# A decoder block on eight cores: output weights loaded into halo buffers as these come free, bias tiles read backwards, the last norm beside its products, heads overlapped

## The chip, the cores and the metric

The kernel runs on the 8 NeuronCores of one Trainium2 chip, four cores on each of two dies. All cores run the same program on their own slice of the sequence, without talking to each other. The metric is device time: microseconds from the first to the last instruction of the slowest core, plus what lies around it. Lower is better. The engines of a core work in parallel and wait for each other through semaphores: TensorE (PE, matrix products), VectorE (DVE), ScalarE (ACT), GpSimd (POOL) and SyncE (SP). In this kernel POOL and SP do nothing but issue transfers (DMAs). POOL's transfers read float32 weights from HBM and write them to SBUF as bfloat16; SP's move data without a cast.

## What is computed

One layer of a decoder: three kinds of head groups side by side on one input projection, an output projection with a residual and a layer norm, and a SwiGLU feed-forward with a residual and a layer norm.

```python
hcat = x @ w_in                       # (B,S,4608): q_d, k_d, v_d, u_sg, v_sg, q_m
for window, dilation in ((128, 1), (512, 4), (2048, 16)):   # 8 heads of 128
    scores = q·k of keys t - dilation*j, j = 0..128, times 128**-0.5, + rel_bias[t5_bucket(dilation*j)]
    o, lse = softmax(scores) @ v, log of the denominator
o_dil = sum of the three o, weighted by softmax of the three lse
o_sg  = gelu(u) * (tril(w_s) @ layer_norm(gelu(v)) + b)     # inside chunks of 128 tokens
o_mem = softmax(q_m @ k_mem) @ v_mem                         # 256 memory tokens, 4 heads
x = layer_norm(ALPHA * x + concat(o_dil, o_sg, o_mem) @ w_out)
x = layer_norm(ALPHA * x + (silu(x @ w_gate) * (x @ w_up)) @ w_down)
```

The model width is 2048, the feed-forward width 5632, the batch 2 of 4096 tokens. Each core computes 1024 tokens of its own and keys and values for a halo of 2048 tokens before them.

## The kernel before

The program is written as one list of operations for each engine, in the order of the code; each operation names the buffers that it reads and writes, and a small scheduler turns these names into semaphore waits. So the order on an engine is the order of the code, and an operation that waits holds up all that is behind it on its engine. `S.alias(old, new)` says that a new buffer lies on the bytes of old ones: whoever writes the new one first waits for all uses of the old ones.

The stages, with the time in which they lie in the profiled execution:

- 0 to 80 us: the gating projections. `xTo` (own tokens) and the weights arrive; `vg_group(pi, t)` makes the gate input of token tile t from weight ring 2 or 3. Between the two rows of groups a small product of `relrep` and `ohs` makes the table `gsb` of bias values, which goes to HBM as `gtab` (24 rows of 384 float32).
- 80 to 313 us: values of own and halo tokens (`v_group`), each tile stored to HBM (`vd`) through 12 staging buffers `vst`, keys and values of the memory, queries of the memory heads. In this stage ACT issues one transfer of 4.6 MB, `tz`, which spreads `gtab` out so that a skewed read gives each bias tile.
- 313 to 661 us: the eight dilated heads. A head has 12 units (four of dilation 1, four of dilation 4, four of dilation 16) and some heads a memory unit. `plan_S` of a unit makes scores on PE, adds the bias tile (T1, T4 or T16h and T16o) on DVE and takes the exponential on ACT; `plan_PV` multiplies by the values and adds into `acc`. A `Stream` of other products fills PE between them: the query and key projections of the next head, in head 7 the first column block of the output projection (`wo0_group`, weights `woc0`, residual `xc0`). At a head's end ACT makes the reciprocal of the denominators in `acc`, and `head_norm` on DVE writes the head's output to `ocatT`. SP loads values (`Vt`, in three parts for the three dilations) and bias tiles of head h+1 when the units of head h have used theirs.
- 661 to 790 us: output projection, column blocks 1 to 3 (`wo_mm(t)`: `c0_part`, three groups) and first layer norm (`ln1_A`, `ln1_B` on DVE), with transposes of the normed rows (`tr1_tile`).
- 770 to 1400 us: gate and up products (`gu_unit(f, tb)`), 44 blocks f in two halves tb of the tokens. Half 0 needs token tiles 0 to 3, half 1 tiles 4 to 7.
- 1400 to 1727 us: down products in eight column blocks of 256, second layer norm, output.

The output weights `woc0` to `woc3` lie on the bytes of the halo input `xTh0` to `xTh3`, so that none could be loaded before the last head's key products over the halo were done; `woc1` to `woc3` wait besides for `Vt16` and `xc0` of head 7.

## Time and profile before

| | |
|---|---|
| Median of 3 runs (lowest, highest) | 1744.18 us (1721.1, 1748.15) |
| The profiled execution | 1728.3 us |
| its span on the slowest core, core 1 | 1726.7 us |
| spans of the other cores | 1716.8 to 1722.2 us |
| mean granted TensorE clock, all cores | 0.980 to 0.982 |
| PE busy, DVE busy, ACT busy | 94%, 29%, 16% of the span |

The eight cores do the same work and end within 10 us of each other. 1.6 us of the profiled execution's time lie outside the span. The runs shown differ by 27 us among themselves, and the profiled one lies in the lower part of them.

### The profile page before, as it was taken

What the parts mean: (1) busy time and instruction counts of PE and PEld (TensorE: products, weight loads), DVE (VectorE), ACT (ScalarE), POOL (GpSimd) and SP (SyncE); (2) the same over time, 40 slices, a digit from 0 to 9 for tenths busy, and PEclk for the clock granted to TensorE, in tenths of its full rate; (3) what the DMA queues carried; (4) which work ended last, traced back from release to release, by engine and by line L of the source; (5) the groups of instructions that cost most, each with busy time, mean ns of one, the idle gap of its engine ahead of it and who ended that gap; (6) DMA issues with size and microseconds to landing.
All of it is one profiled execution on the core that took longest, in us unless ns stands there. A gap on an engine that the chain in (4) does not pass through costs nothing.

```text
span 1726.7 us, 27809 instructions; the slowest of 8 cores (1716.8 to 1726.7 us)
## 1 busy us (share of the span) xinstructions
PE 1625.5 (94%) x11126; PEld 1009.1 (58%) x11126; DVE 498.7 (29%) x828; ACT 270.4 (16%) x467; POOL 95.1 (6%) x135
## 2 busy tenths in 40 slices
PE   4899999999999976997999999999999999999994
PEld 2588876455555543443444444444444478888993
DVE  0053100155555543883100010001000111111158
ACT  0211110244444421233000000000000000000000
POOL 2100000000000010000001010000000000110000
PEclk9999999999999998998999999999999999999997
DMA  9999798334333389445449467544444354455534
GB/s 142 157 169 169 128 103 123 67 61 82 77 67 67 73 180 203 125 138 129 81 74 140 74 93 123 82 82 79 74 74 74 49 187 68 68 82 86 90 98 146
DMA packets 155268, 180.64 MB, mean 105 GB/s; under 512 B 54623, under 2 KB 105439, under 8 KB 154760
## 3 DMA queue, kind: packets, MB, share of 16 engines
q0 software_dynamic: 63152, 114.30, 42.2%
q1 hardware_dynamic: 88908, 59.85, 13.0%
q10 hardware_dynamic: 3084, 4.72, 2.0%
q8 instruction: 92, 1.51, 0.4%
q14 instruction: 32, 0.26, 0.1%
HBM read 270.03 MB, written 27.82 MB: 172 GB/s over the span
## 4 chain that ended last, share of the span: by engine, by line
PE 80%; DMA 10%; DVE 6%; issue 2%; POOL 1%; ACT 1%; SPq 0%; DVEq 0%; ACTq 0%; POOLq 0%
PE psf L339 75%; DMA vd<-vst 3%; DMA ring<-winsg 3%; DMA woc<-wout 3%; DVE Y L350 1%; DVE Y L355 1%; DMA validf<-valid 1%; DMA xc<-xo 1%; DVE xr L350 1%; PE psf L675 0%; PE psf L674 0%; DVE xr L939 0%; PE psf L698 0%; SPq L295 0%; DVE xr L355 0%
## 5 line engine op out<-in xcount | busy, mean ns | idle before, releaser
L339 PE MATMUL psf<-x1T,gu 128*128 128x512 bf16 x2816 | 611.1, 380 | 5.3 <-ACT x1T L993 5.3
L339 PEld LDWEIGHTS psf<-x1T,gu 128*128 128x128 bf16 x2816 | 276.1, 98 | 339.1 <-issue 9.2
L1019 DVE TENSOR_TENSOR hTa<-psf,sgt 128x512 bf16<-128x512 f32 x64 | 44.3, 692 | 394.6 <-PE psf L339 389.8
L339 PE MATMUL psf<-xTo,ring 128*128 128x512 bf16 x640 | 154.4, 382 | 2.6 <-DVE vst L289 2.6
L1016 ACT ACTIVATE sgt<-psf 128x512 f32<-128x512 f32 x88 | 52.5, 597 | 542.4 <-PE psf L339 542.4
L339 PE MATMUL psf<-xTh,ring 128*128 128x512 bf16 x512 | 126.9, 379 | 0.0
L339 PE MATMUL psf<-wdB,hTa 128*128 128x256 bf16 x1024 | 117.0, 273 | 0.0
L339 PE MATMUL psf<-ring,xTh 128*128 128x256 bf16 x1024 | 112.8, 273 | 1.1 <-DVE vst L289 0.6
L339 PEld LDWEIGHTS psf<-ring,xTh 128*128 128x128 bf16 x1024 | 100.1, 98 | 13.3 <-issue 1.5
L339 PEld LDWEIGHTS psf<-wdB,hTa 128*128 128x128 bf16 x1024 | 99.9, 98 | 11.4
L339 PE MATMUL psf<-woc,ocatT 128*128 128x512 bf16 x384 | 87.5, 388 | 15.2 <-DMA woc<-wout 15.2
L339 PEld LDWEIGHTS psf<-xTo,ring 128*128 128x128 bf16 x640 | 60.9, 99 | 60.9 <-issue 5.1
L1103 DVE SCALAR_TENSOR_TENSOR Y<-Y,psf 128x256 f32<-128x256 f32 (+1 forms) x72 | 28.1, 391 | 215.1 <-PE psf L339 215.1
L339 PE MATMUL psf<-ring,xTo 128*128 128x256 bf16 x768 | 86.6, 275 | 3.2 <-DMA ring<-winsg 3.2
L339 PE MATMUL psf<-wdA,hTa 128*128 128x256 bf16 x768 | 87.8, 273 | 0.0
L339 PEld LDWEIGHTS psf<-ring,xTo 128*128 128x128 bf16 x768 | 75.4, 99 | 13.8 <-issue 4.7
L339 PEld LDWEIGHTS psf<-wdA,hTa 128*128 128x128 bf16 x768 | 75.2, 98 | 8.9
L339 PEld LDWEIGHTS psf<-woc,ocatT 128*128 128x128 bf16 x384 | 38.1, 100 | 62.1 <-issue 19.5
L339 PEld LDWEIGHTS psf<-xTh,ring 128*128 128x128 bf16 x512 | 48.4, 99 | 41.3
L292 POOL DMA_DIRECT2D gu<-wgu x44 | 32.6, 742 | 678.8 <-PE psf L339 530.5
L1019 DVE TENSOR_TENSOR hTb<-psf,sgt 128x512 bf16<-128x512 f32 x24 | 16.6, 692 | 149.2 <-PE psf L339 149.2
L289 DVE CAST vst<-psf 128x256 bf16<-128x256 f32 x48 | 20.3, 423 | 128.0 <-PE psf L339 94.1
(154 smaller groups left out, 1430.0 us busy)
## 6 DMA issues: line engine op xcount, KB each, us to landing
gu<-wgu POOLq DMA_DIRECT2D x44, 1024.0 KB, 9.0
wdB<-wd POOLq DMA_DIRECT2D x16, 704.0 KB, 14.8
wdA<-wd POOLq DMA_DIRECT2D x12, 704.0 KB, 15.2
xTh<-xTh POOLq DMA_DIRECT2D x8, 1024.0 KB, 44.5
ring<-winqk POOLq DMA_DIRECT2D x8, 1024.0 KB, 10.7
woc<-wout POOLq DMA_DIRECT2D x8, 1024.0 KB, 21.4
Y<-x1d SPq DMA_DIRECT2D x8, 1024.0 KB, 13.1
vd<-vst SPq DMA_DIRECT2D x96, 64.0 KB, 10.7
```

What stands on the lines that cost most here:

```text
L289: S.op("dve", lambda e: e.tensor_copy(out=out_ap, in_=in_ap), reads=reads, writes=writes)
L292: return lambda e: e.dma_start(out=out_ap, in_=in_ap, max_dma_last_dim=4096)
L339: return [(lambda e, ps, k=k: e.matmul(ps, lhsT=lhs(k), rhs=rhs(k), start=(k == 0), stop=(k == n - 1))) for k in range(n)]
L350: S.op("dve", lambda e: e.scalar_tensor_tensor(out=buf_ap, in0=buf_ap, scalar=mv[:, 0:1], in1=g_ap, op0=ALU.subtract, op1=ALU.mult), reads ...
L355: S.op("dve", lambda e: e.scalar_tensor_tensor(out=out_ap, in0=buf_ap, scalar=mv[:, 2:3], in1=b_ap, op0=ALU.mult, op1=ALU.add), reads=list ...
L1016: S.op("act", lambda e: e.activation(out=sgt[tb][:, :], in_=ps, func=AF.Silu), reads=[bn], writes=[f"sgt{tb}"])
L1019: S.op("dve", lambda e: e.tensor_tensor(out=hT_ap(f_, slice(tb * 512, (tb + 1) * 512)), in0=ps, in1=sgt[tb][:, :], op=ALU.mult), reads=[bn ...
L1103: S.op("dve", lambda e: e.scalar_tensor_tensor(out=ap, in0=ap, scalar=ALPHA, in1=ps, op0=ALU.mult, op1=ALU.add), reads=[bn, f"Y{c}_{t}"], ...
```

## The change

- **Output weights.** `woc0` to `woc2` and `xc0` get a place each on one of the four halo buffers, `woc3` on the query and key rings 0 and 1. A list `freed` loads each as soon as head 6's stream has read the old buffer for the last time (after its groups 1, 2, 3, 4 and 8). The waits for `Vt16` and `xc0` are gone.
- **Bias tiles.** The table is built in reverse order of distance, the transfer `tz` is dropped, the tiles are read straight from `gtab`, and DVE reads them backwards (`[:, ::-1]`).
- **Heads overlapped.** The last `plan_PV` of a head and its reciprocal run after the first `plan_S` of the next head (not at the step from head 6 to 7). A first exponential is placed ahead of the heads. The groups of `wo0` name head 6's output apart from the rest (`late`).
- **Front.** Weight ring 2 arrives in two halves; all eight groups do their first half, then their second. The bias table's products stand after both rows of `vg_group`.
- **First norm.** The variance's epsilon goes into ACT's square root, and DVE's add for it is dropped, in all three norms. Half 0 of `gu_unit(2, ·)` moves ahead of the transposes of tile 7.
- **Last norm.** The second half of column block 6 and block 7 become one group of 384 columns for each token tile, with one DVE operation to take it out of PSUM; the norm of tile t follows its products at once, but for its first 256 columns, which follow the next tile's statistics.

```diff
-        woc = [A(f"woc{c}", [128, 16, 512], BF16, 16 * c * K) for c in range(4)]
+        woc = [A(f"woc{c}", [128, 16, 512], BF16, off * K) for c, off in enumerate((48, 32, 0, 128))]
-        xc0 = A("xc0", [128, 8, 512], F32, 128 * K)
+        xc0 = A("xc0", [128, 8, 512], F32, 16 * K)
...
             if g.pos == 0:
                 S.op("pe", f, reads=g.rd, writes=[bn])
             else:
-                S.op("pe", f, reads=g.rd, cont=[bn])
+                S.op("pe", f, reads=g.rd if g.late is None else g.rd + g.late[1], cont=[bn])
...
         def sdev(mv, mn):
-            S.op("dve", lambda e: e.tensor_scalar_add(out=mv[:, 2:3], in0=mv[:, 1:2], scalar1=LN_EPS), reads=[mn], writes=[mn])
-            S.op("act", lambda e: e.sqrt(out=mv[:, 2:3], in_=mv[:, 2:3]), reads=[mn], writes=[mn])
+            S.op("act", lambda e: e.activation(out=mv[:, 2:3], in_=mv[:, 1:2], func=AF.Sqrt, bias=eps[:, :]),
+                 reads=[mn, "eps"], writes=[mn])
...
-        load_ring(2, d_winsg, 0)
+        for i, wn in ((0, "ring2x"), (1, "ring2")):
+            S.dma("pool", cast_dma(ring[2][:, 8 * i:8 * i + 8, :], piece(d_winsg, 0)[:, 8 * i:8 * i + 8, :]), f"s_{wn}", writes=[wn])
...
-        run_all([vg_group(0, t) for t in range(8)])
+        first = [vg_group(0, t) for t in range(8)]
+        for g in first:
+            g.rd = XTO + ["ring2x"]
+            run_mms(g, 8)
+        for g in first:
+            g.rd = ["ring2"]
+            run_mms(g, 8)
         load_ring(2, d_winv, 2)
         load_xTh(2)
+        run_all([vg_group(1, t) for t in range(8)])
         for r in range(3):
...
-        run_all([vg_group(1, t) for t in range(8)])
...
-        S.dma("act", plain_dma(bass.AP(d_tz, 0, [[TZROW, 24], [385, 128], [1, 384]]),
-                              bass.AP(d_g, 0, [[GROW, 24], [0, 128], [1, 384]])), "s_tz", reads=["g"], writes=["tz"])
...
-            S.dma("sp", plain_dma(T1[:, :], bass.AP(d_tz, (3 * h) * TZROW + 127, [[384, 128], [1, 256]])),
-                  "s_t1", reads=["tz"], writes=["T1"])
+            S.dma("sp", plain_dma(T1[:, :], bass.AP(d_g, 3 * h * GROW, [[1, 128], [1, 256]])),
+                  "s_t1", reads=["g"], writes=["T1"])
...
-                                                          in1=TT[:, :].unsqueeze(1).broadcast_to([128, 2, 256]), op=ALU.add),
+                                                          in1=TT[:, ::-1].unsqueeze(1).broadcast_to([128, 2, 256]), op=ALU.add),
...
-            return Group(mms, OCA + ["wo0"], evac)
+            return Group(mms, [o for o in OCA if o != "oc6"] + ["wo0"], evac, late=(14, ["oc6"]))
...
+        freed = [(1, ["xTh3"], ["wo0"], lambda: load_wo(0)), (2, ["xTh2"], ["wo1"], lambda: load_wo(1)),
+                 (3, ["xTh1"], [f"xc0_{t}" for t in range(8)], load_xc0), (4, ["xTh0"], ["wo2"], lambda: load_wo(2)),
+                 (8, ["ring0", "ring1"], ["wo3"], lambda: load_wo(3))]
...
+        S.op("act", lambda e: e.activation(out=rdm[:, 0:1], in_=validf[:, 0:1], func=AF.Exp), reads=["validf"], writes=["rdm"])
...
             for i, (pS, pPV) in enumerate(units):
+                if h == 7 and i == 0:
+                    pend()
+                    head_recip()
                 pS()
                 if h > 0 and i == 1:
                     head_norm(h - 1)
-                if h == 7 and i == 1:
-                    for c in range(1, 4):
-                        load_wo(c, ["Vt16", "xc0_0"])
                 q = -(-stream.left() // (2 * (n - i)))
                 stream.emit(q)
-                if i >= 1:
-                    units[i - 1][1]()
+                if pend is not None and not (h == 7 and i == 0):
+                    pend()
+                    if i == 0:
+                        head_recip()
                 stream.emit(q)
+                pend = pPV
+                while h == 6 and freed and stream.i >= freed[0][0]:
+                    _, old, new, load = freed.pop(0)
+                    S.alias(old, new)
+                    load()
...
-        S.alias([f"wo{c}" for c in range(4)], HT[:64])
+        S.alias([f"wo{c}" for c in range(3)] + [f"xc0_{t}" for t in range(8)], HT[:64])
...
-        gu_unit(0, 0)
-        tr1_tile(6)
-        gu_unit(1, 0)
-        tr1_tile(7)
         S.alias(["xr2", "xr2b"], ["gu2"])
         load_gu(2)
+        gu_unit(0, 0)
+        gu_unit(1, 0)
+        tr1_tile(6)
+        gu_unit(2, 0)
+        tr1_tile(7)
...
         for t in range(8):
-            wd_tile(7, t)
+            g = wd_group(t, [(wd6[1], 128), (wdb[1], 256)], ["wd61"], Y5[:, t, 384:768], [f"Y6_{t}", f"Y7_{t}"], [6, 7])
+            run_mms(g, NF)
+            g.rd = ["wd1"]
+            run_mms(g, NF)
             ln2_A(t)
-            if t < 6:
-                wd_tile(6, t + 2, 128, 128, wd6[1], "wd61")
             if t >= 1:
-                ln2_B(t - 1)
-        ln2_B(7)
+                ln2_C(t - 1)
+            ln2_B(t)
+        ln2_C(7)
```

SP's list from head 7's first values on, before (`Vt` of 9, 12 and 24 blocks are the values for dilation 1, 4 and 16, T the bias tiles):

```order
L295 DMA Vt<-vd 128x9x128
L295 DMA T_63<-tz 128x256
L295 DMA Vt<-vd 128x4x128 x3
L295 DMA T_64<-tz 128x256
L295 DMA Vt<-vd 128x16x128
L295 DMA Vt<-vd 64x8x128 x2
L295 DMA T16h<-tz 128x64
L295 DMA T16o<-tz 64x64 x2
L295 DMA xc_116<-xo 128x8x512
L295 DMA xr_117<-xo 128x1536
L295 DMA xr_118<-xo 128x1536
```

The same stretch of SP's list now:

```order
L294 DMA Vt<-vd 128x9x128
L294 DMA T_63<-gtab 128x256
L294 DMA xc_117<-xo 128x8x512
L294 DMA Vt<-vd 128x4x128 x3
L294 DMA T_64<-gtab 128x256
L294 DMA xr_118<-xo 128x1536
L294 DMA xr_119<-xo 128x1536
L294 DMA Vt<-vd 128x16x128
L294 DMA Vt<-vd 64x8x128 x2
L294 DMA T16h<-gtab 128x64
L294 DMA T16o<-gtab 64x64 x2
```

The residual `xc0` moved ahead of the values for dilation 4, and the residuals `xr` ahead of the values and bias tiles for dilation 16.

PE's list where head 0 ends and head 1 begins, before (scores are `psf<-QT,KN`, products with values `psf<-pT,Vt`, the stream `psf<-xTo,ring`; the first row is the last piece of head 0's last unit):

```order
L782 MATMUL psf<-pT_73,vones 128x256
L674 MATMUL psf<-QT_56,KN_58 128x128
L675 MATMUL psf<-QT_56,KN_58 128x128
L674 MATMUL psf<-QT_56,KN_58 128x128
L675 MATMUL psf<-QT_56,KN_58 128x128
L339 MATMUL psf<-xTo,ring_47 128x512 x10
L674 MATMUL psf<-QT_56,KN_58 128x128
```

And now:

```order
L681 MATMUL psf<-QT_56,KN_58 128x128
L682 MATMUL psf<-QT_56,KN_58 128x128
L340 MATMUL psf<-xTo,ring_47 128x512 x5
L782 MATMUL psf<-pT_73,Vt 128x128
L786 MATMUL psf<-pT_73,Vt 128x64 x2
L782 MATMUL psf<-pT_73,Vt 128x128
L786 MATMUL psf<-pT_73,Vt 128x64 x2
L788 MATMUL psf<-pT_73,vones 128x256
L789 MATMUL psf<-pT_73,vones 128x256
L340 MATMUL psf<-xTo,ring_47 128x512 x5
L681 MATMUL psf<-QT_56,KN_58 128x128
```

The last unit's products moved behind the next head's first scores and five products of its stream.

PE's list where head 7 begins, behind its first scores, with what an operation waits for, before (`psf<-woc` is the output projection's first column block):

```order
L847 MATMUL psf<-woc_111,ocatT 128x512 [waits s_wo0]
L847 MATMUL psf<-woc_111,ocatT 128x512 x9
L674 MATMUL psf<-QT_56,KN_58 128x128
L675 MATMUL psf<-QT_56,KN_58 128x128
L674 MATMUL psf<-QT_56,KN_58 128x128
L675 MATMUL psf<-QT_56,KN_58 128x128
L847 MATMUL psf<-woc_111,ocatT 128x512 [waits E_dve]
L847 MATMUL psf<-woc_111,ocatT 128x512 x4
```

And now:

```order
L854 MATMUL psf<-woc_112,ocatT 128x512 [waits s_wo0]
L854 MATMUL psf<-woc_112,ocatT 128x512 x9
L681 MATMUL psf<-QT_56,KN_58 128x128
L682 MATMUL psf<-QT_56,KN_58 128x128
L681 MATMUL psf<-QT_56,KN_58 128x128
L682 MATMUL psf<-QT_56,KN_58 128x128
L854 MATMUL psf<-woc_112,ocatT 128x512 [waits E_dve]
L854 MATMUL psf<-woc_112,ocatT 128x512 x4
```

Here nothing moved: the eleventh product of the first group still waits for DVE.

## Rows read from the trace of the kernel before

**Rows 1.** Waits of PE: what for, us in total, times, longest.

```profile
PE psf L339 <- DMA woc<-wout: 15.2, 1, 15.2
PE psf L698 <- ACT pT L685: 14.1, 8, 7.9
PE psf L339 <- ACT x1T L993: 5.3, 1, 5.3
PE psf L446 <- DVE relrep L421: 4.7, 1, 4.7
...
PE psf L339 <- DMA ring<-winsg: 3.2, 1, 3.2
PE psf L339 <- DVE vst L289: 3.1, 2, 2.6
```

**Rows 2.** Timeline of PE, head 7: start, us, what, idle before.

```profile
633.58 0.26 PE L698 MATMUL psf<-pT,Vt 128*128 128x128 bf16 x1 [7.85 <-ACT pT L685]
...
649.12 0.28 PE L748 MATMUL psf<-QS,KH 128*128 128x64 bf16 x4
...
660.89 6.64 PE L339 MATMUL psf<-woc,ocatT 128*128 128x512 bf16 x30
682.78 6.36 PE L339 MATMUL psf<-woc,ocatT 128*128 128x512 bf16 x15 [15.25 <-DMA woc<-wout]
```

**Rows 3.** Timeline of DVE in the same stretch.

```profile
630.61 0.69 DVE L843 SCALAR_TENSOR_TENSOR xc<-xc,psf 128x512 f32<-128x512 f32 x1 [11.93 <-DMA xc<-xo]
```

**Rows 4.** DMA issues, 458.0 to 465.2 us: count, KB each, us to landing.

```profile
ring<-winqk POOLq DMA_DIRECT2D x1, 1024.0 KB, 10.2
Vt<-vd SPq DMA_DIRECT2D x1, 512.0 KB, 10.7
```

**Rows 5.** DMA issues, 574.0 to 577.5 us.

```profile
Vt<-vd SPq DMA_DIRECT2D x1, 512.0 KB, 4.8
```

**Rows 6.** DMA issues, 565 to 567 us.

```profile
Vt<-vd SPq DMA_DIRECT2D x3, 128.0 KB, 3.2
```

**Rows 7.** DMA issues, 604 to 606 us.

```profile
Vt<-vd SPq DMA_DIRECT2D x3, 128.0 KB, 5.4
```

**Rows 8.** DMA issues, 620.0 to 620.6 us.

```profile
xc<-xo SPq DMA_DIRECT2D x1, 2048.0 KB, 10.4
```

**Rows 9.** Timeline of SP, head 6.

```profile
588.52 0.38 SPq L295 DMA_DIRECT2D Vt<-vd  x1
```

**Rows 10.** Timeline of all engines, last stage.

```profile
1643.56 1.95 PE L339 MATMUL psf<-wd6b,hTa 128*128 128x128 bf16 x32
...
1655.38 1.28 ACT L344 ACT_TABLE_LOAD   x1 [264.52 <-DVE mv_d L343]
...
1671.55 0.15 DVE L343 TENSOR_SCALAR mv_d<-mv_d 128x1 f32<-128x1 f32 x1
1671.66 0.29 DVE L1103 SCALAR_TENSOR_TENSOR Y<-Y,psf 128x128 f32<-128x128 f32 x1
...
1672.66 1.28 DVE L350 SCALAR_TENSOR_TENSOR Y<-Y,mv_d,ln2g 128x1024 f32<-128x1024 f32 x1
...
1680.93 1.28 DVE L350 SCALAR_TENSOR_TENSOR Y<-Y,mv_d,ln2g 128x1024 f32<-128x1024 f32 x1
...
1700.33 1.47 PE L339 MATMUL psf<-wdB,hTb 128*128 128x256 bf16 x12
...
1723.81 0.48 DVE L355 SCALAR_TENSOR_TENSOR Y<-Y,mv_d,ln2b 128x256 f32<-128x256 f32 x1
```

**Rows 11.** Timeline of PE, first norm to feed-forward.

```profile
770.29 7.07 PE L339 MATMUL psf<-x1T,gu 128*128 128x512 bf16 x32
...
797.39 32.80 PE L339 MATMUL psf<-x1T,gu 128*128 128x512 bf16 x142 [5.27 <-ACT x1T L993]
```

**Rows 12.** Windows, heads 1 to 5: busy us (count) of PE, PEld, DVE, ACT, POOL; clock; DMA.

```profile
345.00:574.00 229.00, 225.00 (x1681) 129.20 (x1679) 134.63 (x195) 101.07 (x167) 3.71 (x5) 1.00 0.34 70
```

**Rows 13.** Timeline of DVE, a bias tile's add.

```profile
459.10 0.68 DVE L681 TENSOR_TENSOR st<-psf,T 128x512 f32<-128x512 f32 x1
```

More of the change, by code:

```diff
@@ L329, in emit @@
                     m = min(n, len(g.mms) - g.pos)
+                    if g.late is not None and g.pos < g.late[0]:
+                        m = min(m, g.late[0] - g.pos)
                     run_mms(g, m)
@@ L598, in load_V4 @@
                          for m in range(3)], "s_v4", reads=VD[h // 2], writes=["Vt4"])
[L599 to L600 removed]
+            S.dma("sp", plain_dma(T4[:, :], bass.AP(d_g, (3 * h + 1) * GROW, [[1, 128], [1, 256]])),
+                  "s_t4", reads=["g"], writes=["T4"])
         def load_V16(h):
@@ L857, in head_norm, with load_xc0, head_recip @@
                  reads=["acc"], writes=[f"oc{h}"])
+        def load_xc0():
+            S.dma("sp", plain_dma(xc0[:, :, :], d_xo.ap().rearrange("(t p) c -> p t c", p=128)[:, :, 0:512]), "s_xc0",
+                  writes=[f"xc0_{t}" for t in range(8)])
+        freed = [(1, ["xTh3"], ["wo0"], lambda: load_wo(0)), (2, ["xTh2"], ["wo1"], lambda: load_wo(1)),
+                 (3, ["xTh1"], [f"xc0_{t}" for t in range(8)], load_xc0), (4, ["xTh0"], ["wo2"], lambda: load_wo(2)),
+                 (8, ["ring0", "ring1"], ["wo3"], lambda: load_wo(3))]
+        def head_recip():
+            S.op("act", lambda e: e.activation(out=acc[:, 1, :], in_=acc[:, 1, :], func=AF.Ln), reads=["acc"], writes=["acc"])
+            S.op("act", lambda e: e.activation(out=acc[:, 1, :], in_=acc[:, 1, :], func=AF.Exp, scale=-1.0),
+                 reads=["acc"], writes=["acc"])
+        S.op("act", lambda e: e.activation(out=rdm[:, 0:1], in_=validf[:, 0:1], func=AF.Exp), reads=["validf"], writes=["rdm"])
         run_all(qk_groups(0))
-        wo_on = []
         mem_of = {0: [0, 1], 1: [2], 2: [3], 3: [4], 4: [5], 5: [6], 6: [7], 7: []}
+        pend = None
         for h in range(8):
@@ L870, in build_program @@
             else:
-                S.alias(["ring0", "ring1"], [f"xc0_{t}" for t in range(8)])
-                S.dma("sp", plain_dma(xc0[:, :, :], d_xo.ap().rearrange("(t p) c -> p t c", p=128)[:, :, 0:512]), "s_xc0",
-                      writes=[f"xc0_{t}" for t in range(8)])
                 S.alias(["QT0", "QS0", "KN0", "KH0", "KO0"], ["xr0", "xr1", "xr0b", "xr1b"])
@@ L882, in build_program @@
                     head_norm(h - 1)
-                if h == 7 and i == 1:
-                    for c in range(1, 4):
-                        load_wo(c, ["Vt16", "xc0_0"])
                 q = -(-stream.left() // (2 * (n - i)))
                 stream.emit(q)
-                if i >= 1:
-                    units[i - 1][1]()
+                if pend is not None and not (h == 7 and i == 0):
+                    pend()
+                    if i == 0:
+                        head_recip()
                 stream.emit(q)
-                if h == 6 and not wo_on and stream.left() <= 64:
-                    wo_on.append(1)
-                    S.alias([f"xTh{j}" for j in range(4)], [f"wo{c}" for c in range(4)])
-                    load_wo(0)
-            units[-1][1]()
-            stream.emit(1000)
-            S.op("act", lambda e: e.activation(out=acc[:, 1, :], in_=acc[:, 1, :], func=AF.Ln), reads=["acc"], writes=["acc"])
-            S.op("act", lambda e: e.activation(out=acc[:, 1, :], in_=acc[:, 1, :], func=AF.Exp, scale=-1.0),
-                 reads=["acc"], writes=["acc"])
-            if h == 7:
-                head_norm(7)
+                pend = pPV
[3 more added lines that the diff above has]
+                    load()
+            stream.emit(1000)
+        pend()
+        head_recip()
+        head_norm(7)
         ATT = ["st0", "st1", "st0b", "st1b", "pT0", "pT1", "pT2", "acc"]
@@ new lines, in ln2_B, with ln2_C, wd_mms @@
+        def ln2_B(t):
+            recip(mv_d[:, t, :], f"mv2_{t}")
+            ln2_part(t, Y1[:, :, t, :], 256, 1024, ln2b1, [f"Y{c}_{t}" for c in range(1, 5)])
+            ln2_part(t, Y5[:, t, :], 1280, 768, ln2b5, [f"Y{c}_{t}" for c in range(5, 8)])
+        def ln2_C(t):
+            ln2_part(t, Y0[:, t, :], 0, 256, ln2b0, [f"Y0_{t}"])
+        def wd_mms(t, w, lo, n):
+            return [(lambda e, ps, k=k: e.matmul(ps[:, lo:lo + n], lhsT=hT_ap(k, slice(t * 128, (t + 1) * 128)), rhs=w[:, k, :],
+                                                 start=(k == 0), stop=(k == NF - 1))) for k in range(NF)]
@@ L1101, in evac, with wd_group @@
+        def wd_group(t, parts, rd, ap, names, stats):
             def evac(ps, bn):
-                ap = Yt(c)[:, t, col:col + n]
                 S.op("dve", lambda e: e.scalar_tensor_tensor(out=ap, in0=ap, scalar=ALPHA, in1=ps, op0=ALU.mult, op1=ALU.add),
-                     reads=[bn, f"Y{c}_{t}"], writes=[f"Y{c}_{t}"])
-                if stats:
-                    S.op("dve", lambda e: e.bn_stats(out=stats_d[:, t, c, :], in_=Yt(c)[:, t, :]), reads=[f"Y{c}_{t}"],
+                     reads=[bn] + names, writes=names)
+                for c in stats:
+                    S.op("dve", lambda e, c=c: e.bn_stats(out=stats_d[:, t, c, :], in_=Yt(c)[:, t, :]), reads=[f"Y{c}_{t}"],
```

78 lines of the change are left out of this document (37 added, 41 removed).

## The prediction

> **What bounds the kernel now.** I read the page's busy times first: PE is busy 94% of the span (the table above), so only its idle time and the ends of the span can be won, about 100 us in all. Next the list of PE's waits, longest first [rows 1]: a 15.2 us wait for the output weights, 14.1 us in eight waits for an exponential (one of them 7.9), 5.3 for the transposed norm, 4.7 for the bias table, 3.2 for a weight ring, 3.1 for staging buffers. Then the timelines around the longest. In head 7 PE stands still 7.85 us and then, after the head, 15.25 us [rows 2]; the first of these is named after ACT, but DVE stood 11.93 us at the same time for the residual `xc0` [rows 3], and the biased scores are queued behind that on DVE. Last the end: PE's last product begins at 1700.33 and takes 1.47, DVE ends at 1724.3 [rows 10]; there DVE is the bound. In between, some 850 us of feed-forward, PE has no wait in the list, and the change leaves it as it is.
>
> **The change part by part.** Savings are counted against the profiled execution's 1728.3 us, of which 1.6 lie outside the span.
>
> Front. The 3.2 us for ring 2 go: its first half comes ahead of the rest of the same transfer, and 64 products cover the second half. The 4.7 us for the bias table go too: 128 products of the second row now stand ahead of it. What is late next is ring 3's next weights, behind the same saturated queue, wanted 7.9 us earlier; I take back 0.9. Gain 7.0, from 3 to 7.9.
>
> Staging. `tz` is gone; the stores behind the staging buffers ran beside it, and I take the whole 3.1 us. From 1 to 4: the products after such a pause may also run faster.
>
> Heads. Of the 14.1 us, 6.25 belong to seven steps outside the long wait. At six of them (and at the start, where the early exponential takes a table load out of the way) the next exponential waited behind the old head's reciprocal on ACT. Now scores and five stream products come first, and the reciprocal runs behind the first exponential. The second exponential now queues behind the reciprocal, but its products with values come two pieces of the stream later. I take 6.2, from 3 to 6.2. The step into head 7 is left as it was: PE's list shows the same wait for DVE on the eleventh product of the first group, so `late` gains nothing there.
>
> Reversed bias reads. No row shows one. The plain add of 512 elements takes 0.68 us [rows 13]. The lower bound is nothing; the trace gives no reason for a gain. The upper bound I put at four times, a rival below. I take nothing, the row's own price, since data type, count and operands stay. 
>
> Output weights and head 7. Won are 7.85, if `xc0` is there in time, 15.25, and the slow products behind it: 15 took 6.36 us where 30 had taken 6.64 before the pause, so 6.36 - 3.32 = 3.0 [rows 2]. Sum 26.1. Now the price. Loading starts half a head earlier for `woc0` and 35 to 50 us earlier for the others, so POOL's queue is full during all of SP's loads for head 7, which were kept apart from it by the dropped waits. A row shows what that does: 512 KB of values take 4.8 us with POOL's queue empty [rows 5] and 10.7 beside one 1 MB ring load [rows 4], a factor 2.2; the values for dilation 4 took 3.2 alone [rows 6] and 5.4 beside `woc0` [rows 7], a factor 1.7. The rows agree; it gives no price of its own.
>
> SP's list for head 7 is, in order, values and bias for dilation 1 (from 588.5 [rows 9]), `xc0`, values and bias for dilation 4, two residuals `xr`, values and bias for dilation 16: some 5.3 MB. At the quiet rate of `xc0`, 2 MB in 10.4 us [rows 8], that is 27.5 us; times 1.7 it ends at 635, times 2.2 at 649. By the same sum `xc0`, at the end of the first 2.4 MB, lands at 610 to 616, before DVE's old pause begins (630.6 - 11.9 = 618.7). The first scores of dilation 16 stand at 649.1 [rows 2]; less the 7.85 and the slow products after it this becomes 640. So the last transfer comes 5 us early to 9 us late, and short rows of 256 bytes are worse than `xc0`'s, as the 4.8 us for a quarter of its bytes show. I take a wait of 6 us on the bias tile of dilation 16, on DVE, with the slow products that follow such a pause on PE, 3 us: 9 in all. `woc3` comes last on POOL's queue: eight pieces at the 10.2 us of a contended one [rows 4], from some 8 us before SP's loads on, end by 662, and its first product, 6.6 us behind the head's end at 660.9 [rows 2] with as much lost here as won, is wanted near 667. Net gain 17.1, from 4 to 27.
>
> First norm to feed-forward. From PE's first gate product at 770.29 to the one at 797.39 [rows 11] the time is set by DVE and ACT, not by PE. The change puts 32 more products into it, 32 x 0.221 (6.64 / 30) = 7.1 us, that are then done. Against it: ACT has one more activation ahead of tile 7's copies, with a DVE product between, and the first such product now waits for the last stores of `xc0`, whose bytes it writes over. I take 2 for that, bounds 0 to the 5.3 us wait that is there. DVE's dropped adds are 0.15 each and give about 1 us over eight tiles, which I leave in the bound. Gain 5.1, from 2 to 8.
>
> Last norm. PE's stretch runs from 1643.56 to 1701.8, 7.28 us a tile [rows 10]. DVE needs 1680.93 - 1672.66 = 8.27 a tile and begins the first norm only after the second tile. Now it drops the epsilon add (0.15) and one of two PSUM reads (0.29): 7.8. The first tile is out at 1650.8. Then 8 x 7.8 = 62.4, and once the table load of 1.3 us, which no other work hides any more, end at 1714.5 instead of 1724.3. The square root of the other tiles hides behind the previous tile's last part. Gain 9.8, from 7 to 11.
>
> Sum: 7.0 + 3.1 + 6.2 + 17.1 + 5.1 + 9.8 = 48.3; 1728.3 - 48.3 = **1680.0 us**. The median of the runs shown is 16 above the profiled execution and the lowest 7 below; I leave the forecast at 1680 and put this spread into the range.
>
> **The rivals.**
>
> 1. *The queues don't collide.* The last transfer for head 7 is in time (it is up to a factor of about 1.85 on the quiet sum): no 9 us, 1671. For it: `xc0` moves in large rows, and DMA is busy only 34% of the heads' stretch [rows 12]. Against it: the factor 2.2 for just these values.
> 2. *The wait comes back whole.* If short rows get less still (the sum above times 2.6 or more), `xc0` is late too, values for dilation 4 after it, and head 7 ends when POOL's queue is empty. Then all of the gain of the head but 4 us is gone: 1693. For it: no run here has long loads beside these; against it, POOL's queue itself runs dry by 662.
> 3. *Reversed reads are slow.* Of this place there are 96 adds, in each of the eight heads. In 229 us of heads DVE is busy 134.6 [rows 12], so 94 are free, some 128 over all heads. At a factor f the adds cost 96 x 0.68 x (f - 1) = 65 (f - 1) more. Up to f = 2.9 this is free time; at f = 4 it is 195 - 128 = 67 us over, and with the other gains 1680 + 67 = 1747, slower than before. It decides the sign from f = 3.7 on. For it: nothing in the trace; against it, the plain add already takes 1.3 ns an element [rows 13].
> 4. *The change does not do what it says.* Each stall goes but is followed by the next late transfer (ring 3, `woc3`, the first norm's tables): half of the sum, 1704. The step into head 7, seen in the order, is such a case.
>
> **How the numbers follow.** The forecast, 1673 to 1687 in the profile's terms, has 0.45; rival 1 has 0.25, rival 2 has 0.17, rival 3 has 0.04, rival 4 has 0.09. The likeliest is 1680. The range takes in rivals 1 and 2 with their own bounds: below, 1671 less the 7 us by which the lowest run lies under the profiled one and some bounds that come out well, 1658; above, 1693 with 10 of the 16 us by which the median lies over it, 1703. Rival 3 and most of rival 4 are left out. A measurement of this kernel can tell about 2% from no change, 35 us. Of the forecast and rival 1 nearly all is faster by more than that, of rival 2 somewhat over half, since 1693 lies on the line, of rival 4 a fifth; rival 3 lies within up to f = 4.2 and is slower beyond. Faster 0.81, within 0.16, slower 0.03.
>
> **What would show it.** In the changed profile PE's wait list should have no wait for `woc`, none over 1 us at the start but the first, none for `vst`; the window of the heads should have PE busy but for well under 1 us a head. In head 7, DVE's or PE's longest wait should be for the bias tile or values of dilation 16, about 6 us; none means rival 1, waits for `xc0` or for dilation 4 rival 2. The bias add should still take 0.68; 1.3 or more would move DVE's share of the heads, and only 2.5 or more the time. DVE should end within 14 us of PE's last product, with 7.8 us a tile. I am wrong if a wait appears where no row has one now: in the first norm, for its tables, or in the values' stage, for ring 3.

## The result, and the profile after

| | before | after |
|---|---|---|
| Median of the undisturbed runs on one chip | 1719.1 us (2 runs) | 1695.3 us (3 runs) |
| Ratio, 95% interval | | 0.9858, 0.9836 to 0.9881 |
| The same, on a second chip | 1723.1 us | 1699.8 us, 0.9858, 0.9834 to 0.9882 |
| The profiled execution; its slowest core | 1728.3; 1726.7 us | 1693.8; 1692.0 us |
| Mean of the eight cores' spans in it | 1720.0 us | 1684.8 us |

Left out of all ratios, medians and means are executions more than 1.5% above the fastest of their kernel or with one die at a lower clock (1744 and 1748 us before, 1887 after); the others are called undisturbed. The change wins 1.4%, some 24 us between the medians and 34.5 between the profiled executions; the forecast was 1680 from 1728.3, 48 us.

The waits of PE after, on the slowest core (us in total, times, longest), answer to [rows 1]:

```profile
PE psf L388 <- DMA xTo<-xTo: 21.3, 1, 21.3
PE psf L705 <- ACT pT L692: 18.4, 2, 10.2
PE psf L340 <- DMA kvs<-wkv: 6.6, 2, 4.3
PE psf L340 <- ACT x1T L1011: 4.6, 1, 4.6
PE psf L854 <- DVE ocatT L863: 3.5, 1, 3.5
PE psf L340 <- DVE vst L288: 0.9, 1, 0.9
```

The waits for `woc`, for the ring and for the table are gone, as meant. But `pT` has two waits of together 18.4 us where before it had eight of 14.1, the longest 7.9, and `kvs`, the weights of the memory's keys and values, is new. Both long ones lie in head 7. First PE there (start, us, what, idle before and for whom), against [rows 2]:

```profile
603.96 1.24 PE L854 MATMUL psf<-woc,ocatT 128*128 128x512 bf16 x5 [3.50 <-DVE ocatT L863]
...
622.75 0.26 PE L705 MATMUL psf<-pT,Vt 128*128 128x128 bf16 x1 [10.23 <-ACT pT L692]
623.56 2.34 PE L854 MATMUL psf<-woc,ocatT 128*128 128x512 bf16 x5
626.17 1.26 PE L854 MATMUL psf<-woc,ocatT 128*128 128x512 bf16 x5
...
659.90 9.88 PE L340 MATMUL psf<-woc,ocatT 128*128 128x512 bf16 x45
```

The 45 products behind the head now run without a gap, where 15.25 us stood before. The five products behind the 10.23 us take 2.34 instead of the usual 1.24: PE comes out of such a pause slower, and from 620 to 640 its mean granted clock is 0.67, a mean of stretches at either of its levels, 1.2 and 2.4 GHz. The two waits are named after ACT, but ACT had nothing to do. DVE's timeline, which answers to [rows 3], names the transfers:

```profile
619.78 0.69 DVE L850 SCALAR_TENSOR_TENSOR xc<-xc,psf 128x512 f32<-128x512 f32 x1 [15.97 <-DMA xc<-xo]
636.92 0.69 DVE L688 TENSOR_TENSOR st<-psf,T 128x512 f32<-128x512 f32 x1 [11.94 <-DMA T<-gtab]
```

So `xc0` is 16.0 us late, and the bias tile of dilation 4 another 11.9. That is the second rival's picture, not the forecast's, in which only dilation 16 is late. SP's own timeline shows how (the second number is the time that issuing took):

```profile
572.28 0.38 SPq L294 DMA_DIRECT2D Vt<-vd  x1
572.81 3.36 SPq L294 DMA_DIRECT2D T<-gtab  x1
576.32 1.17 SPq L294 DMA_DIRECT2D xc<-xo  x1
587.80 28.54 SPq L294 DMA_DIRECT2D Vt<-vd  x3
616.49 6.11 SPq L294 DMA_DIRECT2D T<-gtab  x1
```

The three loads of values for dilation 4 take 28.5 us to issue, and the bias tile behind them is not even asked for until 616.5. Beside it POOL's timeline, where the four `woc` are issued at 564.38, 568.83, 578.20 and 597.47:

```profile
564.38 1.48 POOL L291 DMA_DIRECT2D woc<-wout  x2 [42.02 <-PE psf L340]
...
597.47 1.48 POOL L291 DMA_DIRECT2D woc<-wout  x2 [17.79 <-PE psf L789]
```

The DMA issues of 562 to 645 us (count, KB each, median us to landing), against [rows 6 to 8]:

```profile
woc<-wout POOLq DMA_DIRECT2D x8, 1024.0 KB, 34.1
xc<-xo SPq DMA_DIRECT2D x1, 2048.0 KB, 43.4
```

and the window from the first freed buffer to the landing of head 7's last values (span, busy us of PE, PEld, DVE, ACT, POOL; granted clock; DMA share; GB/s):

```profile
564.00:643.00 79.00, 56.84 (x384) 31.87 (x383) 31.43 (x45) 21.86 (x37) 5.91 (x8) 0.85 0.98 182
```

`xc0` takes 43.4 us instead of 10.4, the DMA engines are busy for 98% of 79 us, and PE stands for a good quarter of that. The mean granted clock there is 0.85; in head 1 to 5 it is 1.00, with no idle PE at all (before, 4.0 of 229 us were idle [rows 12]):

```profile
345.00:555.00 210.00, 210.00 (x1577) 121.78 (x1576) 127.91 (x185) 94.22 (x157) 3.71 (x5) 1.00 0.44 73
```

The reversed bias add, from DVE's timeline in an earlier head, against [rows 13]:

```profile
508.76 0.68 DVE L688 TENSOR_TENSOR st<-psf,T 128x512 f32<-128x512 f32 x1
```

The end of the program, against [rows 10]. PE's last product:

```profile
1674.06 1.47 PE L1123 MATMUL psf<-wdB,hTb 128*128 128x256 bf16 x12
```

and DVE's last operation:

```profile
1689.21 0.48 DVE L356 SCALAR_TENSOR_TENSOR Y<-Y,mv_d,ln2b 128x256 f32<-128x256 f32 x1
```

DVE ends 14.2 us after PE; before, 1724.3 less 1701.8 is 22.5. It takes 7.8 us a tile, as forecast, by the starts of one operation in the last two tiles:

```profile
1676.17 1.28 DVE L351 SCALAR_TENSOR_TENSOR Y<-Y,mv_d,ln2g 128x1024 f32<-128x1024 f32 x1
1683.99 1.28 DVE L351 SCALAR_TENSOR_TENSOR Y<-Y,mv_d,ln2g 128x1024 f32<-128x1024 f32 x1
```

One core is a poor witness: the cores of this execution differ by 15 us, and the slowest one of before started head 7 five us behind the mean. So I read four marks on all eight cores and took means: the first score of head 7, the first addition of `c0_part` on DVE, the first down product, the end. The marks are rounded to 0.1 us, and the table has their differences. Each kernel was profiled twice (the second time on other chips).

| mean of 8 cores, us | before | after | won | before, 2nd | after, 2nd | won | forecast |
|---|---|---|---|---|---|---|---|
| start to head 7 | 608.9 | 593.5 | 15.4 | 610.1 | 598.6 | 11.5 | 16.3 |
| head 7 to `c0_part` | 73.6 | 69.3 | 4.3 | 72.8 | 72.6 | 0.2 | 17.1 |
| to the first down product | 703.9 | 696.9 | 7.0 | 703.8 | 696.8 | 7.0 | 5.1 |
| to the end | 333.6 | 325.1 | 8.5 | 333.5 | 325.0 | 8.5 | 9.8 |
| sum | 1720.0 | 1684.8 | 35.2 | 1720.2 | 1693.0 | 27.2 | 48.3 |

The last two rows stand near the forecast in both profiles, the first row in one of them. The second row is the one that fails, by 13 to 17 us.

### The profile page after: what moved, and what is told of

Read it like the earlier page. It is cut to its first block, busy times and chain, and to the rows that moved or that the text cites. A ratio compares the mean times of both kernels' runs of the same rounds, so it can differ in the third digit from the quotient of the medians.

```text
span 1692.0 us, 27740 instructions; the slowest of 8 cores (1676.6 to 1692.0 us)
## 1 busy us (share of the span) xinstructions
PE 1619.5 (96%) x11126; PEld 1008.9 (60%) x11126; DVE 492.1 (29%) x797; ACT 271.4 (16%) x468; POOL 95.8 (6%) x136
## 4 chain that ended last, share of the span: by engine, by line
PE 84%; DMA 7%; DVE 3%; SPq 2%; issue 1%; POOL 1%; ACT 0%; DVEq 0%; ACTq 0%; POOLq 0%
PE psf L340 62%; PE psf L1123 16%; DMA ring<-winsg 3%; DMA kvs<-wkv 2%; SPq L294 2%; DMA trilf<-tril 1%; DMA T<-gtab 1%; DVE Y L351 1%; PE psf L854 1%; PE psf L682 1%; PE psf L681 1%; DVE Y L356 1%; PE psf L705 0%; PE psf L707 0%; PE psf L708 0%
## 5 line engine op out<-in xcount | busy, mean ns | idle before, releaser
L1128 DVE SCALAR_TENSOR_TENSOR Y<-Y,psf 128x256 f32<-128x256 f32 (+2 forms) x64 | 26.9, 420 | 208.9 <-PE psf L1123 208.9
L340 PEld LDWEIGHTS psf<-ring,xTo 128*128 128x128 bf16 x768 | 74.7, 98 | 10.4 <-issue 1.6
L692 ACT ACTIVATE pT<-st 128x512 bf16<-128x512 f32 x64 | 40.1, 628 | 117.0 <-DVE st L688 114.5
```

What stands on the lines that cost most here:

```text
L340: return [(lambda e, ps, k=k: e.matmul(ps, lhsT=lhs(k), rhs=rhs(k), start=(k == 0), stop=(k == n - 1))) for k in range(n)]
L692: S.op("act", lambda e: e.activation(out=pTt[pi][:, :], in_=stt[si][:, :], func=AF.Exp), reads=[f"st{si}"], writes=[f"pT{pi}"])
L1128: S.op("dve", lambda e: e.scalar_tensor_tensor(out=ap, in0=ap, scalar=ALPHA, in1=ps, op0=ALU.mult, op1=ALU.add), reads=[bn] + names, write ...
```

## The experiments

The theory: POOL's long weight rows and SP's short rows share the DMA engines, and the early weights hold back the loads that head 7 waits for. All ratios are against the kernel before on the same chip; "mean" is the mean of the cores' spans over the undisturbed runs.

**One part undone, one order changed.** First the output weights as before:

```diff
-  freed = [(1, ["xTh3"], ["wo0"], ...), ... (8, ["ring0", "ring1"], ["wo3"], ...)]
+  if h == 6 and not wo_on and stream.left() <= 64: load_wo(0)
...
+  pend(); load_xc0(); load_xr(0); load_xr(1)      # h == 7, i == 0
...
+  for c in range(1, 4): load_wo(c, ["Vt16", "xc0_0"])   # h == 7, i == 1
```

> The changed kernel with one part undone: the output weights and xc0 are loaded at the old times (woc0 late in head 6; xc0 and xr behind the values of dilation 16; woc1 to woc3 when those and xc0 have landed); the new places in memory and all other parts stay. Theory (the early loads share the queues with head 7's values and give back what they win): PE's old waits return, 15.2 for woc and about 8 for xc0, and the new ones of 10.2, 8.1 and 3.5 go; the part is worth only some 3 us, so 1694 to 1701 against 1693.8. Rival (the part's gain is there and another part loses the missing time): 26 us slower than the changed kernel, 1715 to 1722.

Measured: 1701.4 us, 0.9873 (0.9842 to 0.9905), 3 us over the changed kernel's ratio. Its waits, from PE's list:

```profile
PE psf L340 <- DMA woc<-wout: 14.7, 1, 14.7
PE psf L705 <- ACT pT L692: 11.1, 1, 11.1
```

The whole part is worth only what 0.9873 and 0.9858 differ by, 0.15%, inside the intervals. From head 7 to `c0_part` this kernel takes 73.6 us on the mean of the cores, as the kernel before does, though the weights lie in their new places. So the time that is missing in this stage is lost by the early loads, and neither by the places nor by another part.

Then the hold on `woc1` to `woc3` put back, `woc0` and `xc0` left early:

```diff
-  (2, ["xTh2"], ["wo1"], lambda: load_wo(1)), ...
+  for c in range(1, 4): load_wo(c, ["Vt16"])      # h == 7, i == 1
```

> The changed kernel, but woc1, woc2 and woc3 wait again for head 7's values of dilation 16, as before; woc0 and xc0 stay early, and SP's list keeps its new order. Theory (POOL's long weight rows starve SP's loads): xc0 lands within 20 us of its issue, not 43, values for dilation 4 are in time, the waits of 10.2 and 8.1 in head 7 go; woc1 to woc3 start near 612 and need about 51 us, so the first product for woc1 waits at most 10: 1675 to 1688. Rival (the order on SP alone: 2 MB of xc0 ahead of the values for dilation 4, xr ahead of those for dilation 16): the waits stay, and a wait for woc of 10 or more comes on top, 1694 to 1706.

Measured: 1694.6 us, 0.9830 (0.9803 to 0.9856). PE's list has no wait for `pT` over 0.3, but

```profile
PE psf L340 <- DMA woc<-wout: 12.3, 1, 12.3
```

and on the other cores up to 19.6. `xc0` lands in 11.1 us, and the values for dilation 4 are issued in 1.9 (DMA issues from 565 us, SP's timeline):

```profile
xc<-xo SPq DMA_DIRECT2D x1, 2048.0 KB, 11.1
```

```profile
590.88 1.91 SPq L294 DMA_DIRECT2D Vt<-vd  x3
```

So it is POOL's queue that starves SP's, as the theory says; its time is missed, because what head 7 no longer waits for stands behind it. The rival's time came, by the wait for `woc` that it had named; but SP's order was as in the changed kernel, and head 7 did not wait, so its cause falls.

SP's order alone:

```diff
-  freed = [(1, ["xTh3"], ["wo0"], ...), (2, ["xTh2"], ["wo1"], ...), (3, ["xTh1"], [xc0], load_xc0), ...
+  freed = [(1, ["xTh3"], [xc0], load_xc0), (2, ["xTh2"], ["wo0"], ...), (3, ["xTh1"], ["wo1"], ...), ...
-  load_xr(0); load_xr(1)                          # ahead of the values of dilation 16
+  load_xr(0); load_xr(1)                          # h == 7, i == 1
```

> The changed kernel with SP's list in the order of need and all weights as early as in it: xc0 takes the first halo buffer that comes free and is issued ahead of head 7's values for dilation 1; xr0 and xr1 come behind the bias tiles of dilation 16; woc0 to woc2 take the other three buffers. Theory (starved by POOL's queue): values for dilation 4 and 16 still land late, because 8 MB of weights are queued beside them; some of the 18 us of waits in head 7 stays, 1683 to 1692. Rival (order on SP alone): both waits go, 1672 to 1678.

Measured: 1691.0 us, 0.9811 (0.9785 to 0.9836), in the theory's range. Two waits stay in head 7, the first of them now under another name (for `ocatT`, that is, for DVE):

```profile
PE psf L854 <- DVE ocatT L863: 10.0, 1, 10.0
PE psf L705 <- ACT pT L692: 6.6, 1, 6.6
```

So the rival, by which both go, falls. But SP's order is worth something of its own: from head 7 to `c0_part` it takes 63.7 us on the mean of the cores, 5.6 to 8.9 less than the changed kernel.

The bias tiles as before (`tz` written by ACT and read, no `[:, ::-1]`, the table in its old order):

```diff
-  S.dma("sp", plain_dma(T1[:, :], bass.AP(d_g, 3 * h * GROW, [[1, 128], [1, 256]])), ...
+  S.dma("sp", plain_dma(T1[:, :], bass.AP(d_tz, (3 * h) * TZROW + 127, [[384, 128], [1, 256]])), ...
```

> The changed kernel with one part undone: the table is in its old order, tz is written, the bias tiles are read from tz and forwards. Theory (the bias tiles are late only since they queue behind xc0 and the values): the waits in head 7 stay within 3 us of 10.2 and 8.1; what tz costs the staging buffers comes back, 1694 to 1698. Rival (the skewed reads of gtab are slow, or block SP): the waits for T1 and T4 go, 1676 to 1686.

Measured: 1698.1 us, 0.9853 (0.9824 to 0.9882), the ratio of the changed kernel, with

```profile
PE psf L709 <- ACT pT L696: 19.8, 2, 10.2
```

The same two waits with the old tiles: neither the skewed reads nor the reversal causes them.

**Order or total.** The lists in the order of need:

```diff
+  load_wo(1, ["Vt4", "T4"])                       # h == 7, i == 0
   pend()
+  load_xr(0); load_xr(1); load_wo(2, ["Vt16"]); load_wo(3)
```

> The changed kernel with POOL's and SP's lists in the order of need: woc0 and xc0 early as in it; woc1 waits for head 7's values and bias tile of dilation 4, woc2 and woc3 for its values of dilation 16; xr0 and xr1 come behind the bias tiles of dilation 16. Theory (the DMA engines are full from the first freed halo buffer to the last weight, some 78 us, and the order decides whether head 7 or nobody waits): no wait over 3 us in head 7, the wait for woc, 12 to 20 where woc1 was held to dilation 16, falls to at most 6: 1676 to 1685. Rival (what head 7 no longer waits for is only moved behind it): a wait for woc of 12 or more, 1690 to 1696.

Measured: 1695.8 us, 0.9858 (0.9799 to 0.9917); `woc` waits 9 to 21 on the eight cores. The rival's time came. Its trace (slowest core) shows two things that I had not counted: the DMA engines stand nearly still around 598 and move little near 620 us, around the moments at which the next weights are issued (598.56 and 621.50; the last two figures of a row are the DMA share and GB/s)

```profile
597.00:600.00 3.00, 3.00 (x32) 1.76 (x30) 2.45 (x4) 0.79 (x2) 1.44 (x2) 1.00 0.01 2
619.00:622.00 3.00, 3.00 (x23) 1.90 (x22) 2.30 (x3) 0.56 (x2) 0.50 (x1) 1.00 0.56 18
```

and from 643 on `ln1g`, `ln1b` and `xr2`, which are wanted later, run beside `woc2` and `woc3`.

The other side, the changed kernel with two of the four weights not loaded:

```diff
-  (4, ["xTh0"], ["wo2"], lambda: load_wo(2)), (8, ["ring0", "ring1"], ["wo3"], lambda: load_wo(3))]
+  (4, ["xTh0"], ["wo2"], lambda: None), (8, ["ring0", "ring1"], ["wo3"], lambda: None)]
...
-  lambda j: woc[c][:, KB[j], :]
+  lambda j: woc[1][:, KB[j], :]
```

> The changed kernel without the loads of woc2 and woc3: the products of the column blocks 2 and 3 read woc1 again, so two blocks of the projection are made with other weights, and the rest of the work is the same. SP's list keeps its order. Theory (total transfer work in the stretch): POOL's queue is empty some 35 us earlier, xc0 and the values for dilation 4 and 16 land in time or up to 4 us late, 1668 to 1680. Rival (SP's order alone, xc0 ahead of the values for dilation 4): woc0, woc1 and xc0 still stand beside the values for dilation 4, the wait of 10.2 stays and only the second goes, 1683 to 1690.

Measured: 1675.3 us, 0.9708 (0.9694 to 0.9722). From head 7's start to `c0_part` it takes 49.2 us (645.3 less 596.1, means of eight cores) where the changed kernel takes 69.3 to 72.6. SP's order is untouched, and of the two waits 2.5 us are left on the slowest core:

```profile
PE psf L705 <- ACT pT L692: 2.5, 1, 2.5
```

That prices the collision at 20 to 23 us, and at no less, since `xc0` still takes 24 to 34 us to land here.

The front as before:

```diff
-  for i, wn in ((0, "ring2x"), (1, "ring2")): ...
+  load_ring(2, d_winsg, 0)
...
-  for g in first: g.rd = XTO + ["ring2x"]; run_mms(g, 8)
-  for g in first: g.rd = ["ring2"]; run_mms(g, 8)
+  run_all([vg_group(0, t) for t in range(8)])
```

> The changed kernel with the front undone: ring 2 in one piece, the table's products between the two rows of gate groups. The forecast gave this part 7.0 us: 1700 to 1703 against some 1694 to 1698. Theory (the front is bound by what the queues bring up to the memory's keys near 178 us, and PE's earlier start is paid back in the new waits for kvs): the waits of 3.2 for ring 2 and 4.7 for the table return, those for kvs of 4 to 7 go, 1694 to 1699.

Measured: 1700.4 us, which the forecast's 7.0 would give, but its ratio, 0.9855 (0.9840 to 0.9870), is that of the changed kernel: the kernel before takes 1724.8 us on this chip. In the traces head 7 starts at 599.9 on the mean of eight cores; in ten profiled executions with the new front (the one with the old bias tiles, 598.5, left out) at 593.5 to 598.6, on average 596.5. So the front is worth 3.4 us to the mean core, by single kernels 1.3 to 6.4, in one execution with the old front. The table's wait comes back, in its list

```profile
PE psf L448 <- DVE relrep L423: 4.4, 1, 4.4
```

and no core has a wait for `kvs`, which seven of the changed kernel's eight have (0.8 to 6.6). Here the eight cores start head 7 within 3.2 us of each other, with the new front within 4.9 to 12.8 (8.9 in the changed kernel's first profile), and the slowest one sets the time. The new front is not shown to cause this: in the kernel before, which has the old front and no wait for `kvs`, they start within 7.3 and 10.8 us.

**The kernel before again**, for the base of the forecast:

> The kernel before, once more with a profile. Its profiled execution took 1728.3 where its lowest runs take 1717 to 1722. If that is the spread of one stage, this profile shows which: with a span near 1720, one of the waits or the slow products behind it is shorter by 6 to 8 us; if all stages are alike, it takes 1726 to 1729 again.

Measured: a span of 1730.4 us on core 2 with the mean of the cores at 1720.2. Not one stage but one core is late: it starts head 7 at 617.0, the mean at 610.1. In 24 other undisturbed runs of it the slowest core is on average 4.3 us above the mean of the cores; in the profiled execution that the forecast starts from it is 6.7, in this one 10.2.

**Gaps filled.** Against the kernel with the lists in the order of need:

```diff
-  load_wo(1, ["Vt4", "T4"])
+  load_wo(1, ["xc0_0"])
...
-  load_xr(0); load_xr(1); load_wo(2, ["Vt16"]); load_wo(3)
+  load_wo(2, ["Vt16"]); load_wo(3); load_xr(0, ["wo2"]); load_xr(1)
...
-  S.dma("sp", plain_dma(ln1g[:, :], ...), "s_c2", writes=["ln_g"])
+  S.dma("sp", plain_dma(ln1g[:, :], ...), "s_c2", after=["wo3"], writes=["ln_g"])
...
-  reads=g.rd if g.late is None else g.rd + g.late[1]
+  reads=g.rd if g.late is None or g.pos < g.late[0] else g.rd + g.late[1]
```

> The changed kernel once more, for comparison on one chip with the next two: 1693 to 1698, the mean of its cores 7 to 9 under its slowest one, as before.

> The kernel with the lists in the order of need, and three things more: woc1 waits for xc0 instead of the values for dilation 4 (so the DMA engines have work between 592 and 600 us); xr0 and xr1 wait for woc2, and ln1g with all that is behind it on SP for woc3, so that nothing that is wanted later stands beside the last weights; and the first group of wo0 waits for head 6's output only at its last product. Theory (79 us of transfers stand between the first freed buffer and head 7's end, and only gaps and later transfers among them cost time beyond it): no wait in head 7 over 2, the wait for ocatT of 2.1 goes, woc waits 2 to 8 on every core: 8 to 13 faster than the changed kernel, mean of the cores 1672 to 1678. Rival (the sum is kept whatever the order): woc waits 10 to 20 again, within 4 of the changed kernel.

> The same, but woc2 and woc3 follow woc1 without a wait for the values of dilation 16. Theory (POOL's long rows starve SP's short ones): the values of dilation 16, 5.3 to 6.4 us with POOL's queue empty, take 20 or more, a wait of 2 to 8 for pT comes back in head 7, and the wait for woc is shorter by as much: within 3 of the kernel with the hold. Rival (a queue of short rows is not starved, it was xc0 ahead of it): no wait in head 7, and 3 to 8 faster than the kernel with the hold.

Measured: the changed kernel 1699.8 us (1693 to 1698 was expected), mean 1690.6; with gaps filled 1683.0 us, 0.9764 (0.9744 to 0.9785), mean 1676.0, 16.8 us faster where 8 to 13 was expected; without the hold on `woc2` 1693.2 us, 0.9829 (0.9811 to 0.9846), mean 1685.6. The middle one in PE's list:

```profile
PE psf L340 <- DMA woc<-wout: 10.9, 1, 10.9
...
PE psf L854 <- DVE ocatT L863: 1.3, 1, 1.3
```

`woc` waits 5.8 to 10.9 on the eight cores (2 to 8 was expected), `pT` nowhere over 0.3; for `ocatT` 1.3 of 2.1 stay. From head 7 to `c0_part` it takes 57.9 us (654.5 less 596.6). So the sum is not kept whatever the order: 14.7 of the 72.6 us go with the same bytes. What the single changes among these are worth was not tried, but for two: the wait for `ocatT` is 0.9 us shorter, and the last kernel differs by one wait on POOL. There, in PE's list, DVE's timeline and SP's:

```profile
PE psf L782 <- ACT pT L771: 18.8, 1, 18.8
```

```profile
649.94 0.42 DVE L765 TENSOR_TENSOR st<-psf,T16h 128x256 f32<-128x256 f32 x1 [20.86 <-DMA T16o<-gtab]
```

```profile
603.68 23.00 SPq L294 DMA_DIRECT2D Vt<-vd  x3
```

and the landing of the 512 KB of values for dilation 16, first with the hold, then without it (DMA issues from 599 us):

```profile
Vt<-vd SPq DMA_DIRECT2D x1, 512.0 KB, 15.7
```

```profile
Vt<-vd SPq DMA_DIRECT2D x1, 512.0 KB, 34.7
```

The wait without the hold is 16.0 to 20.9 on the eight cores, where I expected 2 to 8, and 10 us are lost instead of 3: short rows get less than I thought even after two traces. `woc` then is in time.

The stage from head 7 to `c0_part` in all runs with other loads, us on the mean of the cores: 73.6 with the weights as before, 67.6 with gaps filled but without the hold on `woc2`, 67.1 with `woc1` to `woc3` held, 66.0 in the order of need, 63.7 with SP's order alone, 57.9 with gaps filled, 49.2 with half the weights; the changed kernel takes 69.3 and 72.6.

**The last norm as before**, in the changed kernel:

```diff
-  g = wd_group(t, [(wd6[1], 128), (wdb[1], 256)], ...); run_mms(g, NF); ... ln2_A(t); ln2_C(t - 1); ln2_B(t)
+  wd_tile(7, t); ln2_A(t); wd_tile(6, t + 2, 128, 128, wd6[1], "wd61"); ln2_B(t - 1)
```

> The changed kernel with the last norm undone: the second half of block 6 and block 7 as separate groups, the norm of a tile after the next tile's products; the epsilon stays in ACT's square root, and all else is as in the changed kernel. Theory (the forecast's term of 9.8, of which DVE's dropped add, 8 x 0.15, is kept): from the first product of block 0 to the end 332 to 334 us, not 325, and 6 to 9 slower than the changed kernel. Rival (DVE is the bound at the end in either order, and only its work counts): within 3 of the changed kernel.

Measured: 1701.2 us, 0.9897 (0.9878 to 0.9917). From the first down product to the end it takes 331.5 us (1696.2 less 1364.7; 332 to 334 was expected) against 325.1: the new order is worth 6.4 us, and of the 8.5 measured in all 2.1 are left, of which the dropped add is 8 x 0.15 = 1.2.

## Why the prediction was wrong

**The step that failed** is the term "Output weights and head 7", 17.1 us, and in it the price of the collision. What it wins was right: 26.1 were forecast, and with half of the weights out of the way 73.6 - 49.2 = 24.4 are there. The price was put at 9, one wait for the bias tile of dilation 16. That tile was in time; measured are 20 to 23, by waits for `xc0` and the bias tile of dilation 4. I multiplied SP's quiet time of 27.5 us by 1.7 to 2.2, from a load beside one 1 MB ring load [rows 4] and from three small ones beside `woc0` [rows 7]. Here SP's list took 72.9 us from its first issue at 572.3 to its last landing near 645.2, a factor of 2.65, and `xc0` 43.4 against 10.4 [rows 8], a factor of 4.2, beside up to four weights. POOL's eight pieces, which I had put at 82 us, took 71.3, from 564.4 to 635.7. So of two queues that are work of the same 16 engines, with a share of 0.98 for 79 us, it was SP's that I priced too low.

The trace of before had a sign that the prediction passes over: issuing itself takes longer beside a load of POOL's. For the values of dilation 16 it took 7.14 us beside the ring load of [rows 4] and 2.80 without one [rows 5]:

```profile
458.06 7.14 SPq L295 DMA_DIRECT2D Vt<-vd  x3
...
574.78 2.80 SPq L295 DMA_DIRECT2D Vt<-vd  x3
```

The second rival had the mechanism word for word ("`xc0` is late too, values for dilation 4 after it"), its condition was met (2.65, where it asks for 2.6 or more), and its price (all of the gain of the head but 4 us) was nearly right: 4.3 and 0.2 are left. Its time, 1693, is near the one that came, 1693.8 in the profiled execution and up to 1700.9 in the other undisturbed runs, but that is in part luck: by its reason head 7 ends when POOL's queue is empty, and here the last weight lands at 635.7, head 7's last products begin at 659.5. I held against it that POOL's queue would run dry by 662. It does run dry, but only when head 7 has paid.
**The base.** The sum was taken from one execution whose slowest core was 6.7 us above the mean of the cores, and that mean is nearly the same in the two profiles (1720.0 and 1720.2; in the other undisturbed runs, by series, 1713.2 to 1719.0). The undisturbed median is 1719.1, 9 us under the 1728.3 that the forecast starts from; that is most of what lies between a gain of 24 us by the medians and of 34.5 by the profiled executions. Of the changed kernel's undisturbed runs the slowest core is 4.7 to 9.4 above the mean. On the second chip the mean core gains 27.6 us over the undisturbed runs (1718.2 to 1690.6), the slowest 25.6 (1722.45 to 1696.85).

**Front, staging, heads**: 16.3 forecast, 15.4 and 11.5 measured. The front gives 3.4, not 7.0: of "what is late next" I named ring 3 and took back 0.9; late next are the weights `kvs` of the memory's keys, up to 6.6 us, and differently on each core; ring weights (`ring<-winv`, 1.5 to 3.3 us) are late only in the second profile of the changed kernel, on four cores. For `tz` 596.5 against 598.5 is 2.0 of the forecast's 3.1, from one execution; the ratio shows no difference. What is left of the average, 609.5 - 596.5 - 3.4 - 2.0 = 7.6 us, falls to the heads (6.2 forecast). That was not tried alone; PE's idle time there is gone, as forecast. The step into head 7 gained nothing, also as forecast, and lost a little: the wait for `ocatT` was 2.1 us on each core before and is 2.1 to 8.9 now (3.5 on the slowest), because DVE waits there up to 8.2 us for the bias tile of dilation 1. That belongs to the same collision.

**Reversed reads** cost nothing, 0.68 us as before, so the third rival falls. (Its 96 adds are 64 of this size and 64 of half of it, 0.42 us each; together some 71 us, not 65.) The Trainium skill (VectorE: DVE Perf Modes, Mode 1× (REGULAR) — the baseline) says that this mode makes no assumption on strides; the trace agrees.

**First norm to feed-forward** gave 7.0 (forecast 5.1): the 2 us taken back for `gu_unit(2, 0)` and its stores were not paid, the wait for `x1T` fell from 5.3 to 4.6. **Last norm** gave 8.5 (forecast 9.8), with DVE's end 14.2 after PE's last product (forecast: within 14) and 7.8 us a tile; undone alone, the new order gives 6.4 of it.

What stays open: the spread of the cores at head 7's start. That each core waits for other bytes of the same saturated queue fits the differing waits for `kvs`, but was only argued, and the kernel before has a spread of 7.3 and 10.8 us without these waits.

## What to carry to other kernels

A wait that keeps two queues apart may look like lost time and be what feeds the critical one. Before dropping it, add up all queues' transfers between the first freed buffer and the first use, against the time that lies there. Where the sum nearly fills it, load in the order of need, with holds on the long rows, and keep what is wanted later out of the stretch; here one such hold was worth 10 us, and the whole order, with the shorter wait for `ocatT`, 15. Take stage sums from the mean of the cores, and the time from the slowest.

## What was not expected of the hardware

- Issuing is not free behind a full queue: three loads of values with rows of 256 bytes took SP 28.5 us to issue where 1.9 are usual, and the bias tile behind them was asked for that much later.
- How late a load of short rows lands beside a queue of long rows depends on how much is queued there: 512 KB of values landed in 4.8 us with POOL's queue empty [rows 5], in 10.7 beside 1 MB [rows 4], in 15.7 beside one 2 MB weight, and in 34.7 beside three of them.
- Bias tiles read skewed from `gtab` (128 rows that start 4 bytes apart) land in 4.0 us in the heads before the last weights, against 3.0 from `tz`; nobody waits for it there.
